# Own places for the first sixteen slots, and a new order of the work ahead of the first large matmul

**Trace summary.** How to read it: one execution, slowest core, us unless ns; L and a number is a source line. 1 busy time by engine, 2 the same in 40 slices (tenths; PEclk the granted TensorE clock), 3 DMA queues, 4 the chain that set the end, 5 groups by cost and what they waited for, 6 DMA issues and landing times.

```text
span 2661.4 us, 33004 instructions
## 1 busy us (share of the span) xinstructions
PE 2583.1 (97%) x12029; PEld 2126.3 (80%) x12029; DVE 1669.0 (63%) x2235; ACT 1193.2 (45%) x1598; POOL 149.2 (6%) x211
## 2 busy tenths in 40 slices
PE   3999998999999999999999999999999999999998
PEld 3888887878788888888888888877788888888887
DVE  7888987879876755454445665557644545454444
ACT  2543435734444444444334554545454444444443
POOL 1211111111101000000000000000000000000000
PEclk9999998999999999999999999999999999999999
DMA  8988894858878866666555655530566666665554
GB/s 303 348 288 281 287 313 135 302 171 311 284 230 273 263 186 188 190 188 208 193 194 187 195 165 180 175 119 25 165 184 189 190 188 190 189 189 190 192 195 166
DMA packets 269003, 559.40 MB, mean 210 GB/s; under 512 B 22784, under 2 KB 24528, under 8 KB 268240
## 3 DMA queue, kind: packets, MB, share of 16 engines
q1 hardware_dynamic: 235504, 454.62, 54.2%
q0 software_dynamic: 26752, 96.48, 10.9%
q10 hardware_dynamic: 6624, 6.68, 0.7%
HBM read 555.60 MB, written 2.11 MB: 210 GB/s over the span
## 4 chain that ended last, share of the span: by engine, by line
PE 95%; DVE 2%; DMA 1%; ACT 1%; issue 1%; SPq 0%; ACTq 0%; DVEq 0%
PE ps L500 58%; PE ps L505 29%; DMA ada_raw<-in_w_ada 1%; PE ps L536 1%; PE ps L355 1%; PE ps L1487 1%; PE ps L2471 1%; PE ps L2318 1%; PE ps L2502 0%; PE ps L277 0%; PE ps L2482 0%; PE ps L1203 0%; PE ps L2501 0%; PE ps L1916 0%; DVE acc L339 0%
## 5 line engine op out<-in xcount | busy, mean ns | idle before, releaser
L397 DVE TENSOR_TENSOR w_lo<-raw,w_hi 128x1024 fp32r<-128x1024 f32 x846 | 1034.1, 1223 | 825.6 <-PE ps L505 756.9
L391 ACT ACTIVATE w_hi<-raw 128x1024 fp32r<-128x1024 f32 x846 | 894.2, 1061 | 1140.7 <-PE ps L505 531.9
L500 PE MATMUL ps<-w_hi,xt_hi 128*128 128x512 f32 x2488 | 983.8, 395 | 9.3 <-issue 3.6
L500 PE MATMUL ps<-w_hi,xt_lo 128*128 128x512 f32 x2488 | 971.4, 390 | 0.0
L505 PE MATMUL ps<-w_lo,xt_hi 128*128 128x512 f32 x2488 | 666.5, 390 | 1.1 <-DVE w_lo L397 1.1
L500 PEld LDWEIGHTS ps<-w_hi,xt_hi 128*128 128x128 f32 x2488 | 468.5, 188 | 109.6 <-issue 7.2
L505 PEld LDWEIGHTS ps<-w_lo,xt_hi 128*128 128x128 f32 x2488 | 466.9, 188 | 100.3 <-DVE w_lo L397 2.5
L500 PEld LDWEIGHTS ps<-w_hi,xt_lo 128*128 128x128 f32 x2488 | 468.9, 188 | 93.7
L500 PE MATMUL ps<-w_hi,ht_hi 128*128 128x512 f32 x696 | 271.8, 391 | 0.0
L500 PE MATMUL ps<-w_hi,ht_lo 128*128 128x512 f32 x696 | 270.9, 389 | 0.0
L505 PE MATMUL ps<-w_lo,ht_hi 128*128 128x512 f32 x696 | 186.2, 389 | 0.0
(11 more groups left out here) (384 smaller groups left out, 1586.8 us busy)
## 6 DMA issues: line engine op xcount, KB each, us to landing
raw<-in_w_in SPq DMA_DIRECT2D x208, 512.0 KB, 4.7
raw<-in_w_ffn_in SPq DMA_DIRECT2D x176, 512.0 KB, 4.2
ada_raw<-in_w_ada POOLq DMA_DIRECT2D x128, 512.0 KB, 5.3
raw<-in_w_ffn_out SPq DMA_DIRECT2D x88, 512.0 KB, 4.0
raw<-in_w_gate SPq DMA_DIRECT2D x88, 512.0 KB, 3.7
raw<-in_w_up SPq DMA_DIRECT2D x88, 512.0 KB, 4.3
raw<-in_w_down SPq DMA_DIRECT2D x88, 512.0 KB, 3.6
raw<-in_w_out SPq DMA_DIRECT2D x64, 512.0 KB, 4.7
```

The lines of the kernel that those rows point to most:

```text
L391: act.activation(w_hi[:, w % HI, :, :], raw[:, w % RAW, :, :], ACT.Copy).then_inc(hi_ready, 1)
L397: dve.tensor_tensor(w_lo[:, w % LO, :, :], raw[:, w % RAW, :, :], w_hi[:, w % HI, :, :].bitcast(F32), ALU.subtract).then_inc(raw_used, 1)
L500: pe.matmul(bank[t][:, :], g.lhs(part, g.k0 + 2 * s + k, t), w_hi[:, w % HI, k, :], start=(s == 0 and k == 0 and part == 0), stop=False)
```

**Timings so far.**

| what | before |
| --- | --- |
| device time, median of 3 (lowest to highest) | 2663.2 us (2659.4 to 2666.8) |
| the profiled execution: time, span | 2663.21 us, 2661.4 us |
| PE, DVE, ACT, POOL busy | 97%, 63%, 45%, 6% of the span |
| granted TensorE clock, mean | 0.993 |
| chain that ended last, by engine | PE 95%, DVE 2%, DMA 1%, ACT 1%, issue 1% |
| DMA | 559.40 MB, mean 210 GB/s |

**Computes.**

```python
ada = (c_act @ w_ada + b_ada)[:, None, :]          # w_ada: 2048 x 12288, c_act = silu(c): one row
sh1, sc1, gt1, sh2, sc2, gt2 = jnp.split(ada, 6, axis=-1)

h = _rms(x, g_norm1) * (1 + sc1) + sh1
proj = h @ w_in                                     # w_in: 2048 x 8256
...
```

**Change tried.** The first sixteen slots of `w_ada` get a place each (twelve new places in memory that is used later), so their loads are issued without a wait, and each has a semaphore of its own. x is loaded in two halves once six slots have been used, and the mask constants behind it. The gpsimd queue starts once twelve slots have been used, and its first four loads wait for places no longer. Two constants move from the sync queue to ScalarE's. VectorE makes the diagonals of the inverse norms ahead of the last slot and copies their row behind it; it used to make and copy them after the twelfth slot. The first two units of `xt` are multiplied by the row into a buffer `xi` ahead of the scale and shift, which ScalarE (high part) and VectorE (a float32 copy, for the low part) then apply to `xi`. VectorE makes the low part of the first slot of weights between the low parts of the two units. TensorE gets products of an identity matrix (bf16, 128 x 512, into a bank that nobody reads then) ahead of the row product, behind it, and behind the last column sums. Two hunks that only follow from it are left out: the wait for the masks' semaphore, and the other caller of the split `row_vector`.

```diff
--- before.py
+++ after.py
@@ -177,6 +177,8 @@
     GT2, GT1, PROJ = 98304, 106496, 114688
     ada_raw = place("ada_raw", GT2, [ADA, ADA_K * CW])
     ada_raw2 = place("ada_raw2", GT1 + 28672, [ADA, ADA_K * CW])
+    first_raw = [place(f"first_raw{i}", at_i, [ADA, ADA_K * CW])
+                 for i, at_i in enumerate((PROJ + 24576, PROJ + 40960, 184832))]
     gt2 = place("gt2", GT2, [D])
     gt1 = place("gt1", PROJ + 1088 * 4, [D])
     NIN = 8256
@@ -212,7 +214,7 @@
 
     loaded = [sem(f"loaded{i}") for i in range(RAW)]
     ada_loaded = [sem(f"ada_loaded{i}") for i in range(ADA)]
-    ada_first = [sem(f"ada_first{i}") for i in range(ADA)]
+    ada_first = [sem(f"ada_first{i}") for i in range(4 * ADA)]
     ada_used = sem("ada_used")
     raw_used, hi_ready, w_used = sem("raw_used"), sem("hi_ready"), sem("w_used")
     evac_done = sem("evac_done")
@@ -303,17 +305,17 @@
 
         def tile(self, v):
             width = self.blocks[v // self.per][1]
-            own = ada_raw2 if v // self.per >= 22 else ada_raw
+            own = ada_raw2 if v // self.per >= 22 else first_raw[v // ADA - 1] if ADA <= v < 2 * self.per else ada_raw
             return own[:, v % ADA, 0:ADA_K * width].rearrange("p (k n) -> p k n", k=ADA_K)
 
         def load(self, sp, n=1):
             for v in range(self.loads, self.loads + n):
                 col, width = self.blocks[v // self.per]
                 s = v % self.per
-                if v >= ADA:
-                    sp.wait_ge(ada_used, v - ADA + 1)
+                if v >= 2 * self.per:
+                    sp.wait_ge(ada_used, v - (4 * ADA if v < 2 * self.per + ADA else ADA) + 1)
                 sp.dma_start(self.tile(v), wview("w_ada")[:, ADA_K * s:ADA_K * (s + 1), col:col + width]
-                             ).then_inc((ada_first if v < 2 * self.per else ada_loaded)[v % ADA], 16)
+                             ).then_inc(ada_first[v] if v < 2 * self.per else ada_loaded[v % ADA], 16)
             self.loads += n
 
         def multiply(self, dve, n=1):
@@ -322,7 +324,7 @@
                 width = self.blocks[b][1]
                 rows = self.tile(v)
                 if v < 2 * self.per:
-                    dve.wait_ge(ada_first[v % ADA], 16 * (v // ADA) + 16)
+                    dve.wait_ge(ada_first[v], 16)
                 else:
                     dve.wait_ge(ada_loaded[v % ADA], 16 * ((v - 2 * self.per) // ADA) + 16)
                 for k, part in enumerate((acc[:, b % 2, 0:width], acc_odd[:, 0:width])):
@@ -510,6 +512,11 @@
         in_pairs(pe, g, chunk)
         return lambda: middle(g.n - 1, None)
 
+    def keep_busy(pe, n, bank):
+
+        for _ in range(n):
+            pe.matmul(bank[:, :], ident16[:, :], ident16[:, None, :].broadcast_to([P, 4, P]), start=True, stop=True)
+
     turns = dict(n=0, split=0, low=0)
 
     class Turn:
@@ -664,10 +671,11 @@
         pe.matmul(bank[:, 0:SEQ], ones, diag[:, :, :].rearrange("p t q -> p (t q)"),
                   start=True, stop=True).then_inc(row_filled, 1)
 
-    def row_vector(dve, n, bank, inv, meanwhile=lambda: None):
+    def diag_vector(dve, inv):
         for t in range(T):
             dve.tensor_scalar(diag[:, t, :], ident, inv(t), None, ALU.mult).then_inc(diag_ready, 1)
-        meanwhile()
+
+    def row_vector(dve, n, bank):
         dve.wait_ge(row_filled, n + 1)
         dve.tensor_copy(inv_row[:, :], bank[:, 0:SEQ]).then_inc(row_ready, 1)
         dve.wait_ge(row_ready, n + 1)
@@ -695,9 +703,10 @@
             self.n = rms_n["n"]
             rms_n["n"] += 1
 
-        def scalar(self, act):
+        def scalar(self, act, loaded=lambda i: None):
             m = len(self.srcs)
             for i, s in enumerate(self.srcs):
+                loaded(i)
                 last = act.activation(self.junk(i), s, ACT.Square,
                                       accum_out=stat[:, self.col + i:self.col + i + 1])
             last.then_inc(ssq, 1)
@@ -864,7 +873,7 @@
     c_loaded, c_turned = sem("c_loaded"), sem("c_turned")
 
     def start_tensor(pe):
-        pe.wait_ge(c_loaded, 64)
+        pe.wait_ge(c_loaded, 32)
         pe.transpose(ps_turn[1][:, 0:KD], crow[0:KD, :], ident[0:KD, 0:KD]).then_inc(c_turned, 1)
 
     def small_tensor(pe):
@@ -879,25 +888,30 @@
         dve.memset(epsc[:, :], EPS).then_inc(eps_set, 1)
         dve.wait_ge(c_ready, 1)
 
-    def small_vector(dve):
+    def positions_vector(dve):
         dve.wait_ge(start, 16 * NSTART)
         dve.tensor_copy(posr[0:T, :], posi[0:T, :]).then_inc(pos_float, 1)
+
+    def small_vector(dve):
         dve.wait_ge(start_turned, 1)
         dve.tensor_copy(cols[:, :], ps_turn[0][:, 0:P]).then_inc(start_cols, 1)
         dve.tensor_copy(posf[:, 0, :], ps_turn[0][:, SEQ:SEQ + T]).then_inc(start_cols, 1)
         dve.tensor_copy(colb[:, 0:62], ps_turn[0][:, P:P + 62]).then_inc(start_cols, 1)
         dve.tensor_copy(bcol[:, :], ps_turn[0][:, SEQ + T:SEQ + T + 96]).then_inc(start_cols, 1)
-        row_vector(dve, 0, ps_gemm[3], rms_x.vector(dve))
 
     def start_scalar(act):
         act.wait_ge(c_turned, 1)
         act.activation(ccol[:, :], ps_turn[1][:, 0:KD], ACT.Silu).then_inc(c_ready, 1)
         start_loads(act)
+        act.activation(ident16[:, :], ident, ACT.Copy).then_inc(ident_ready, 1)
+        act.wait_ge(ada_used, 6)
+        for t in range(T):
+            act.dma_start(x[:, t, :], A["x"].rearrange("o (t p) d -> p (o t) d", p=P)[:, t, :]).then_inc(x_loaded[t], 16)
+        act.dma_start(masks_in[:, :, :].rearrange("p a b -> p (a b)"), A["const"][:, C_MASKQ:C_CUM]).then_inc(masks_loaded, 16)
+        act.wait_ge(eps_set, 1)
+        rms_x.scalar(act, lambda t: act.wait_ge(x_loaded[t], 16))
+        act.wait_ge(masks_loaded, 16)
         act.activation(masks[:, :, :], masks_in[:, :, :], ACT.Copy).then_inc(masks_ready, 1)
-        act.activation(ident16[:, :], ident, ACT.Copy).then_inc(masks_ready, 1)
-        act.wait_ge(start, 16 * NSTART)
-        act.wait_ge(eps_set, 1)
-        rms_x.scalar(act)
 
     def rowcols16(name):
         return cols[:, ROWS[name][0]:ROWS[name][0] + KD]
@@ -937,20 +951,51 @@
 
     def turn_x_tensor(pe):
         pe.wait_ge(start_cols, 4)
+        for t in range(T):
+            pe.wait_ge(x_loaded[t], 16)
         for v in range(2):
             turn_x.fill(pe, v)
+        pe.wait_ge(ident_ready, 1)
+        keep_busy(pe, 10, ps_gemm[2])
         row_tensor(pe, 0, ps_gemm[3])
 
-    def turn_x_vector(dve):
+    xi = place("xi", PROJ, [2, 2, SEQ])
+    x_shifted = sem("x_shifted")
+
+    def first_units(dve):
+
+        for v in range(2):
+            dve.wait_ge(turn_filled, v + 1)
+            for k in range(2):
+                last = dve.tensor_tensor(xi[:, v, k, :], ps_turn[v][:, k * SEQ:(k + 1) * SEQ], inv_row[:, :], ALU.mult)
+            last.then_inc(turn_scaled, 1)
+        ada.take(dve, 1)
         shift_columns(dve, 0, slice(0, 4), "g1")
+        dve.wait_ge(turn_scaled, 2)
         for v in range(2):
-            turn_x.scaled(dve, v)
+            for k in range(2):
+                kk = 2 * v + k
+                last = dve.tensor_scalar(tmp[:, v, k, :], xi[:, v, k, :], turn_x.scale(kk), turn_x.bias(kk),
+                                         ALU.mult, ALU.add)
+            last.then_inc(x_shifted, 1)
         for v in range(2):
-            turn_x.low(dve, v)
+            dve.wait_ge(x_shifted, v + 1)
+            dve.wait_ge(turn_hi, v + 1)
+            pair = slice(2 * v, 2 * v + 2)
+            dve.tensor_tensor(xt_lo[:, pair, :].rearrange("p a b -> p (a b)"), tmp[:, v, :, :].rearrange("p a b -> p (a b)"),
+                              xt_hi[:, pair, :].rearrange("p a b -> p (a b)").bitcast(F32), ALU.subtract
+                              ).then_inc(turn_lo, 1)
+            if v == 0:
+                weights_low(dve, Count(g_in[0].w))
 
     def turn_x_scalar(act):
-        for v in range(2):
-            turn_x.high(act, v)
+        act.wait_ge(shifted, 1)
+        act.wait_ge(turn_scaled, 2)
+        for kk in range(4):
+            last = act.activation(xt_hi[:, kk, :], xi[:, kk // 2, kk % 2, :], ACT.Identity,
+                                  scale=turn_x.scale(kk), bias=turn_x.bias(kk))
+            if kk % 2 == 1:
+                last.then_inc(turn_hi, 1)
 
     def turned_beside(g, turn, places, delay=3):
 
@@ -1721,9 +1767,6 @@
         first_act(act, u, s)
 
     def front_dve(dve, u, s):
-        if (u, s) == (0, 0):
-            ada.take(dve, 1)
-            turn_x_vector(dve)
         first_dve(dve, u, s)
     g_in[0].beside.act, g_in[0].beside.dve = front_act, front_dve
 
@@ -2670,12 +2713,9 @@
 
     def first_loads(q):
         q.dma_start(crow[0:KD, :], A["c"].rearrange("o (r q) -> (o r) q", q=P)).then_inc(c_loaded, 16)
-        for dst, a, b in ((const[:, 0:C_MASKQ], 0, C_MASKQ), (const[:, C_CUM:NCONST], C_CUM, NCONST),
-                          (masks_in[:, :, :].rearrange("p a b -> p (a b)"), C_MASKQ, C_CUM)):
```

(30 more changed lines are left out.)

**After the run.** Run time stayed within half a per cent, down by 0.25%.

| what | before | after |
| --- | --- | --- |
| device time, median (lowest to highest, 19 runs each) | 2663.11 us (2659.4 to 2672.84) | 2657.38 us (2653.73 to 2660.21) |
| ratio to before, 95% interval | 1 | 0.9975 (0.9968 to 0.9982) |
| the profiled execution: time, span | 2663.21 us, 2661.4 us | 2656.23 us, 2654.4 us |
| last accumulator sum of the front starts | 41.91 us | 34.66 us |
| first large matmul | 47.74 us | 39.61 us |

The medians lie 5.7 us apart, the two profiled spans 7.0 us; executions of one kernel differ by more than these two figures do, so the gain is read as about six to seven (the ratio of 0.9975 is 6.7 us). The column sums are TensorE's small products by ones for later blocks of shift and scale; they stand at the same place in TensorE's order in every kernel here, so their start times serve as milestones.

The account below looks back on a forecast made before the run. Queue loads and VectorE's products bound the front until the first large matmul, TensorE afterwards. Gains of 5.9, 0.9 and 1.6 us make 8.4; about 2 come back, net 6.4, rounded to 6: 2657 us, range 2649 to 2663.

Parts of the forecast that it names:

- The start of the accumulator sum: In the front: the sum of the two accumulators starts at about 36 us instead of 41.91 us, 5.9 us gained.
- nearly full: DMA engines in the wait before the first large matmul: already at 373 GB/s, a share of 1.03.
- only the stretches: Loads of the first sixteen slots: sixteen places save only the time four places held the queue; last slot at about 34 us.
- VectorE's wait of 3.22 us for the row product: VectorE in the front: the change removes this 3.22 us wait, which held the last slots up.
- From that sum to the first matmul: Accumulator sum to first large matmul: scaling by norms beforehand cuts 5.8 us to about 4.9 us, 0.9 us gained.
- Fast first matmuls: First slot of large matmuls, 4.4 us against 2.75 us for the second: identity products keep TensorE fast, 1.6 us gained.
- What comes back: After the first matmul's release: VectorE, already busy, makes more low parts; about 2 us return as waits for low weights.
- The worse outcome that the prediction named: Slow identity products hold the first matmul, last slots and later loads lag: some 9 us come back, kernel takes 2666 us.

**Why the prediction was right in its total, and where it was wrong.**

**Main cause.** The kernel takes 5.7 us less (2657.4 us against 2663.1 us) mainly because the loads of the first sixteen slots no longer wait for four places. With only four in flight again and all else as changed, it took 2662.5 us, a ratio to the kernel before of 0.9999 (0.9990 to 1.0008) against 0.9975 (0.9968 to 0.9982) with sixteen. In the trace the last sum of the accumulators, behind which the first large matmul stands, moves from 41.91 us to 34.66 us with sixteen and only to 39.75 us with four. Before the change the sync queue waited 22.2 us in all until VectorE had used a slot and freed its place, with the change not at all. The other parts of the change are not worth nothing: with four in flight and ScalarE's small loads issued one by one instead of in one go, the kernel took 2658.9 us, a ratio of 0.9986 (0.9977 to 0.9995).

**The start of the accumulator sum: predicted 5.9 us earlier, measured 7.25 us.** The prediction called the DMA engines nearly full and had the sixteen places save "only the stretches" in which the queue was held back, with the last slot landing at about 34 us; it named VectorE's wait of 3.22 us for the row product beside it, which leaves 2.7 of its 5.9 us for the places. It was the other way round in weight. The near-full rate was read between 14 and 22 us; the queue moved 322 and 296 GB/s between 22 and 38 us before and 394 and 381 GB/s after; VectorE took up its last slot at 33.22 us without waiting for it, and its last five slots, from 27.22 us on, without a wait for a load (for the one before, at 25.68 us, it had waited 2.63 us). The depth is worth 5.1 us of the 7.25 us, and the order of VectorE's work, by the wait and the copy in the run that put it back, about 1.8 us.

**From that sum to the first matmul: predicted 0.9 us less, measured 5.83 - 4.95 = 0.88 us.** Scaling by the norms ahead of shift and scale runs from 35.72 to 37.14 us, while TensorE makes the column sums and before VectorE takes them up at 37.18 us, as forecast.

**Fast first matmuls: predicted 1.6 us, measured 1.47 us at the first slot (4.37 us before, 2.90 us after), and nothing in the end.** This is the step that failed by its place in the sum: in the changed kernel it is worth nothing. Without any identity product the first slots are slower and the kernel still takes 2655.4 us, the same ratio of 0.9975 (0.9965 to 0.9986). There TensorE arrives later at the point where, in the changed kernel, it has to wait, and the series of issues that it waits for is shorter (6.7 us instead of 10.5 us); which of the two does it isn't shown. The eight products of high weights in the first slot took 3.58 us without identity products and 1.98 us with them. The Trainium skill, "TensorE: Matmul & The Clock Gate", section "Part 1: The HAM clock gate", says that the array's clock is held back by default and that activity releases it. The pace of these products agrees with that; the granted clock doesn't show it, it reads 1.00 in the first slot in both kernels.

**What comes back: predicted 2 us, as waits for low weights; measured 2.8 us between the second slot (9.60 us ahead) and the third column sum behind (6.83 us ahead), and only in part for low weights.** The wait for low weights is there, 1.77 us, but the kernel before had one of 1.11 us in this stretch too, so that low weights explain only 0.7 us of the difference. What the prediction had not seen is ScalarE: it issues the load of narrow weights and five small loads of rows from 45.53 to 56.02 us and rounds only one slot of weights meanwhile, at 46.42 us, so that TensorE waits another 1.54 us and runs most of the slot behind at a granted clock of 0.50 (4.24 us for a slot that else takes 2.75 us). Before the change the same issues, from 55.14 to 62.45 us, cost a wait of 0.49 us. Taken apart over later units, they took 0.33 us each, no wait for high weights was left, and the kernel took 2654.2 us. With four slots in flight, taking them apart moved the ratio from 0.9999 to 0.9986. The intervals of each of these two pairs overlap by themselves; that both pairs move the same way, and the chain of waits that runs through ScalarE's queue, are what the reading rests on. The Trainium skill, "DMA: Bandwidth & Descriptors", section "Issuing engines are not separate DMA queues", says that transfers started by different engines share the same 16 DMA engines, and that starting them on several engines only saves the sequencer's time to start them, which is usually small next to the transfer itself. The first half agrees with what moving the small loads to the gpsimd queue at the start did: the accumulator sum came 3.55 us later. The second doesn't hold here: five loads of 88 KB together kept ScalarE's queue busy for 10.07 us, and the first of them took 4.29 us to issue where it landed 12.7 us after its issue.

**The total.** The front gained more than was said (9.60 us at the second slot, 8.4 us predicted) and more came back (2.8 us in the traces, 3.9 us if the medians are taken); two terms were off in opposite directions, and the net of 6 us was met. That it was met so closely is in part luck, as the term for fast first matmuls is worth nothing in the end and most of what came back was not the waits for low weights that were forecast. The worse outcome that the prediction named, 2666 us, doesn't follow from its terms: if 9 us of the 8.4 us gained come back, the kernel takes 2663.8 us. A part of it did occur, not in the changed kernel but with the small loads issued one by one, where the ten identity products behind the column sums took 4.28 us and held the first matmul until 40.79 us.

Left open: how much of the remaining 2.2 us at the accumulator sum is the later start of the loads of x and of the gpsimd queue, which no run put back by itself. Also why the series of issues lasts 6.7 to 7.3 us in the two kernels whose first slot is slow (before, and without identity products) and 10.5 to 10.8 us in the three that have identity products and issue in one go from ScalarE. The small loads apart together with no identity products was not run.

**What to carry to other kernels.**

A queue of few places can cost bandwidth even where the DMA share reads 0.9 (here 293 GB/s at a share of 0.87 between 31 and 38 us with four loads in flight, 381 GB/s at 1.04 with sixteen and all else alike): look at the GB/s in the stretch and at who ends the consumer's waits, and price places by a run that only holds the queue back. When the front is pulled in, look at what every engine does at a fixed place behind it: an engine that issues a handful of small loads there is off the critical path until the work in front of it gets faster. Price a local gain (a faster first slot) at a milestone some tens of us later, not where it arises.

**What the runs showed of the hardware that was not expected.**

The identity products don't always speed TensorE up. In the kernel with the small loads one by one the granted clock was 0.50 of full, the lower level of 1.2 GHz, from 36 to 40 us, right while they ran after TensorE had been idle 2.20 us ahead of the row product; they took 4.28 us instead of 2.32 us in the kernel after and delayed the first matmul. In the kernel after the clock fell as well, behind an idle time of 2.78 us, but it read 0.50 only from 33 to 36 us and was back at 1.00 from 37 us on. Without identity products the granted clock reads 1.00 from 24 to 60 us, and yet the first eight products start 0.43 to 0.59 us apart and those from the third product of the second slot on 0.23 us: the clock's record alone doesn't tell the pace, the distance of the products does.

A load of 8 KB can hold the engine that issues it for 4.01 us when it stands behind the 512 KB load of the narrow weights, 64 columns of float32 and so 256 bytes a piece, on the same queue (two others in the same series took 0.48 and 0.67 us), and takes 0.33 us when it is issued apart from it. How much of that is the pieces and how much the fullness of all queues was not taken apart.
